# One inference step of a hybrid backbone on one core: the state-space parameter chain ahead of the modulation, and the turned tokens copied by ScalarE

## The chip, the core and the metric

The kernel runs as one program on one core of a Trainium2 chip. The metric is the device time of one execution in microseconds. The core has TensorE (matrix products into PSUM), VectorE, ScalarE and GpSimd, and SyncE (SP), which here only issues transfers. In the profile they are PE (with PEld for its weight loads), DVE, ACT, POOL and SP.

## The reference, cut to what matters

Two groups of tokens go through one layer with shared weights: 512 latent tokens and 128 context tokens, of width 1024. The modulation comes from a conditioning vector per group; the projection of the normalised and modulated input feeds three branches. One of them is a state-space scan whose coefficients are computed from small parameters that have nothing to do with the tokens.

```
mod = silu(c) @ w_ada + b_ada                        # one row per group, 6 * 1024 wide
shift1, scale1, gate1, shift2, scale2, gate2 = split(mod, 6)
h = rms(x, norm1_g) * (1 + scale1) + shift1
rq, rk, rv, rg, aq, ak, av, su, g_ret, g_att, g_ssm = split(h @ w_in)
...
# state space, per direction; u is su in 32 groups of 16 channels, 64 states each
step = exp(log_dt);  lam = a_re + 1j * a_im
a_bar = exp(lam * step)
b_bar = ((a_bar - 1) / lam) * b_c
bu = einsum('gpi,blgi->blgp', b_bar, u);  bu[edge] += a_bar * s0
xs = scan(a_bar, bu);  y = real(einsum('gop,blgp->blgo', c_c, xs))
```

Retention, attention, the merge of the three branches, and a mixture of 16 experts follow. All data are 32-bit floats.

## The kernel before, in words

Each engine runs its own program. They meet in semaphores, and in six phases whose ends all five engines wait for. This case is about the first phase: modulation, projection and state space.

**The order of the phase** is one list, `ORDER` (L443). TensorE, VectorE and ScalarE each walk through it and do their own part of every step, so a step that stands earlier in the list stands earlier on all three. Numbers in the list are tiles of the projection. The list begins with the step `modulate`, then `params` of the first half of the groups, then `su`, the projection of the state-space channels (five tiles of 128 tokens, 80 products), then `F`, the input matrices of the scan, and so on.

**Modulate.** The modulation's first four blocks of 512 columns (shift and scale) are made as rows n = 0 to 3. For each, TensorE multiplies block n of w_ada by the conditioning (L589, 16 products); VectorE copies the row out of PSUM (L1326) and adds the bias and, for the scale rows, the gain (L1329 to L1332); TensorE turns the row to columns with the matrix `sel` (L598); ScalarE copies the columns out (L1040). Between the rows the tokens are normalised and turned. `TILES_AFTER_ROW` says which tiles stand behind which row: tiles 0 and 1 behind row 1, tiles 2, 3 and 4 behind row 2. For each tile VectorE scales 128 tokens by their root mean square (L1337) into one of two buffers `XN`, TensorE turns eight 128x128 blocks with the identity matrix (L579) into two banks, and VectorE copies these into `HT` (L1354). ScalarE has made the sums of squares (L1036) at the start of its step. At the end VectorE (k = 0 to 4, L1360) and ScalarE (k = 5 to 7, L1046) multiply `HT` by the scale and add the shift in place.

**Params.** GpSimd issues 17 small transfers of parameters (L1925 to L1935) at the start. VectorE waits for all of them and copies two (L1367); TensorE turns ten blocks of 8 rows (L645) and sixteen of 16 rows (L650); VectorE copies these out (L1371, L1375) and runs a long chain of small dependent operations: two exponentials by polynomial (L1295 to L1305), the angle (L1386 to L1391), powers and quotients (`cmul`, L1309 to L1314). ScalarE gives two sines in the middle of it (L1030, L1031).

**PSUM.** The class `Bank` hands out banks in turn and counts them on both sides. Banks 0 to 3 (`vec`) are emptied by VectorE, 4 and 5 (`sca`) by ScalarE, 6 and 7 (`pro`) hold the projection. TensorE waits with `open` until the bank used four (or two) openings earlier is empty.

**Transfers.** SP issues the weight blocks of w_ada and w_in in a fixed order. Blocks 0 to 3 are the modulation's, block 4 is the projection's first. Block 3 goes into the slot of block 0 and block 4 into that of block 1, so SP waits (`w_used`) until TensorE has finished with those before it issues them, and all later issues stand behind such a wait. The three small constants `ident`, `sel` and `upper` (the triangle of the router's counts, used in a much later phase) are issued behind the first token tile and block 0, and TensorE waits for all three before its first step.

Of the kernel before, what the change touches and what calls it, by code (L numbers as in the profile page):

```python
# [9 lines left out]
ACT = mybir.ActivationFunctionType  # L10
AX = mybir.AxisListType

P = 128
# [4 lines left out]
NT = T // P  # L18
# [25 lines left out]
def build(nc, a, STOP=99):  # L44
    ctx = ExitStack()
    sem = lambda name: ctx.enter_context(nc.semaphore(name))
# [7 lines left out]
    ident = sb("ident", [P, P])  # L54
    upper = sb("upper", [P, P])
    ones = sb("ones", [P, P])
    sel = sb("sel", [P, 2, P])
# [3 lines left out]
    HT = sb("HT", [P, KD, T])  # L61
# [38 lines left out]
    XN = r.take(2, D)  # L100
# [13 lines left out]
    U = r.take(GH_, NC)  # L114
# [3 lines left out]
    V = r.take(2, 2, GPH, SC)  # L118
# [146 lines left out]


    phase = sem("phase_joined")
    consts_in = sem("consts_in")
    c_in = sem("c_in")
    x_in = [sem(f"x_tile{t}_in") for t in range(NT)]  # L270
    turned_in, modulated = sem("input_columns_ready"), sem("input_modulated")
    rows_in = sem("rows_in")
    w_in = [sem(f"w_slot{j}_loaded") for j in range(8)]
    w_used = sem("w_blocks_used")
    full_d, free_d = sem("psum_full_for_vector"), sem("psum_emptied_by_vector")
    full_a, free_a = sem("psum_full_for_scalar"), sem("psum_emptied_by_scalar")
# [141 lines left out]
    for n in range(2):  # L418
# [21 lines left out]
    LAST_ORDER = (4, 5, None, 6, 7, None, 8, 9, 10, 11)  # L440


    ORDER = (("modulate", 0), ("params", 0), ("su", 0), ("F", 0), 3, ("K", 0), 2, ("U", 0), 1, ("V", 0), 7, ("Y", 0), ("out", 0), ("params", 1), 5,  # L443
             ("F", 1), 3, ("K", 1), 1, ("U", 1), 1, ("V", 1), 10, ("Y", 1), ("out", 1))
    PARS = 17
    PROJ_TILES = 8 + 5 * NT
    assert sum(x for x in ORDER if isinstance(x, int)) == PROJ_TILES

    TILES_AFTER_ROW = ((), (0, 1), (2, 3, 4), ())
    GATES_IN_KV, GATES_IN_SCORES = (0, 0, 3), (0, 2)  # L450

    KV_ORDER = ((0, 0), (1, 3), (0, 1), (1, 2), (0, 2), (1, 1), (0, 4), (1, 4))

    FULL_A_BEFORE_RET = 4 + 2 * (8 + 3 + 4 + 4)
    FULL_A_BEFORE_LAST = FULL_A_BEFORE_RET + 2 * NT + NT + 2 * NT + NT

    block = ctx.enter_context(nc.Block())
# [3 lines left out]
    def _(sp):  # L461
# [4 lines left out]
        def load_block():  # L466
            n = n_loaded[0]
            n_loaded[0] += 1
            w, rows, c0, cols = blocks[n]
            if slot_before[n] is not None:  # L470
                sp.wait_ge(w_used, slot_before[n] + 1)
            sp.dma_start(W_SLOTS[slot_of[n]][:, 0:rows // P, 0:cols],
                         w[0:rows, c0:c0 + cols].rearrange("(k p) c -> p k c", p=P)).then_inc(w_in[slot_of[n]], 16)

        def load_x(t):
            src = a["x_sample"][0, P * t:P * (t + 1), :] if t < NS else a["x_prompt"][0]
            sp.dma_start(X[:, t, :], src).then_inc(x_in[t], 16)

        load_x(0)
        load_block()  # L480
        for t, src in ((ident, "k_ident"), (sel, "k_sel"), (upper, "k_upper")):
            sp.dma_start(t[:], a[src]).then_inc(consts_in, 16)
        for s in range(2):
            sp.dma_start(bias_row[s:s + 1], a["b_ada"].rearrange("o (n c) -> o n c", n=12)[:, 0:4, :]).then_inc(rows_in, 16)
        sp.dma_start(gain_row, a["norm1_g"].broadcast_to([P, D])).then_inc(rows_in, 16)
# [1 line left out]
            load_x(t)  # L487
        load_block()
        load_block()

        for stage, used in enumerate((FIRST_GATE_BLOCK, FIRST_GATE_BLOCK + 1, FIRST_MERGE_BLOCK, FIRST_LAST_BLOCK)):
            while n_loaded[0] < used + (2, 2, 4, 3)[stage]:
# [61 lines left out]
    def _(pe):  # L554
# [21 lines left out]
        def transposes(chan, blocks_):  # L576
            out = chan.open(pe)
            for j, src in enumerate(blocks_):
                last = nc.tensor.transpose(out[:, P * j:P * j + P], src, ident[:])  # L579
            chan.close(last)  # L580
# [47 lines left out]
        def modulate(_):  # L628
            pe.wait_ge(silu_c, 1)
            for n in range(4):  # L630
                ada_row(n)
                for t in TILES_AFTER_ROW[n]:
                    pe.wait_ge(xn_ready, t + 1)
                    for half in range(2):
                        transposes(vec, [XN[:, t % 2, P * k:P * k + P] for k in range(4 * half, 4 * half + 4)])
                ada_columns(n)
            pe.wait_ge(modulated, 2)

# [89 lines left out]
        def turn_outputs_s5(hf):  # L728
            sca.all_emptied(pe)
            Y = S[0:NC, :].rearrange("c (t f) -> c t f", t=Q)  # L730
            for kb in range(2):
                for th in range(2):
                    out = sca.open(pe)
                    for j in range(4):
                        last = nc.tensor.transpose(out[:, NC * j:NC * j + NC], Y[:, 4 * th + j, P * kb:P * kb + P], ident[0:NC, 0:NC])
                    sca.close(last)

        pe.wait_ge(consts_in, 48)
        steps = dict(params=params, modulate=modulate, su=su_rows, F=turn_F, K=lag_kernels, U=turn_U, V=chunk_inputs, Y=chunk_outputs,
                     out=turn_outputs_s5)  # L740
        for step in ORDER:
# [214 lines left out]
        for t in range(NT):  # L956
# [6 lines left out]
                last = mm(out[:, 0:NE], COLS2[:, t % 2, k, :], WR[:, k, :], start=k == 0, stop=k == KD - 1)  # L963
            vec.close(last)
        pe.wait_ge(masks_ready, 1)
        out = vec.open(pe)
        mb = MB.rearrange("p t e -> p (t e)")
        mm(out[:, 0:NE * NT], upper[:], mb, start=True, stop=True)
# [45 lines left out]
    def _(act):  # L1014
# [18 lines left out]
        def modulate(_):  # L1033
            for t in range(NT):
                act.wait_ge(x_in[t], 16)
                act_done(A(SQ, X[:, t, :], ACT.Square, accum_out=small[:, t:t + 1]))  # L1036
            act.sem_inc(sq_ready, 1)
            for n in range(4):
                src = sca.take(act)
                sca.give(A(MODC[:, n // 2, 4 * (n % 2):4 * (n % 2) + 4, :], src[:, 0:8].rearrange("p (k s) -> p k s", s=2), ACT.Copy))  # L1040
            act.wait_ge(free_a, sca.k)
            act.sem_inc(bc_ready, 1)
            act.wait_ge(turned_in, 1)
            for s, cols in enumerate((slice(0, SAMPLE), slice(SAMPLE, T))):
                for k in range(5, KD):
                    act_going(A(HT[:, k, cols], HT[:, k, cols], ACT.Identity, scale=MODC[:, 1, k, s:s + 1], bias=MODC[:, 0, k, s:s + 1]))  # L1046
            act.wait_ge(act_step, act_steps_so_far())
            act.sem_inc(modulated, 1)
# [229 lines left out]
    def _(dve):  # L1278
# [56 lines left out]
        def modulate(_):  # L1335
            def scaled(t):
                ts(XN[:, t % 2, :], X[:, t, :], small[:, 16 + t:17 + t], None, ALU.mult).then_inc(xn_ready, 1)  # L1337

            dve.wait_ge(rows_in, 48)
            for n in range(4):  # L1340
                if n >= 2:
                    dve.wait_ge(full_a, n - 1)
                mod_row(n, modrow[:, n % 2, :], bias_row[:, n, :], gain_row if n >= 2 else None)
                if n == 0:
                    dve.wait_ge(sq_ready, 1)
                    done(ts(small[:, 8:8 + NT], small[:, 0:NT], 1.0 / D, EPS, ALU.mult, ALU.add))
                    rsqrt(small[:, 16:16 + NT], small[:, 8:8 + NT], small[:, 24:24 + NT])
                    scaled(0)
                for t in TILES_AFTER_ROW[n]:
                    if t + 1 < NT:  # L1350
                        scaled(t + 1)
                    for half in range(2):
                        src = vec.take(dve)
                        vec.give(cp(HT[:, 4 * half:4 * half + 4, P * t:P * t + P], src.rearrange("p (a b) -> p a b", a=4)))  # L1354
            dve.wait_ge(free_d, vec.k)
            dve.sem_inc(turned_in, 1)
            dve.wait_ge(bc_ready, 1)
            for s, cols in enumerate((slice(0, SAMPLE), slice(SAMPLE, T))):
                for k in range(5):
                    going(ts(HT[:, k, cols], HT[:, k, cols], MODC[:, 1, k, s:s + 1], MODC[:, 0, k, s:s + 1], ALU.mult, ALU.add))  # L1360
            dve.wait_ge(dve_step, steps_so_far())
            dve.sem_inc(modulated, 1)
# [748 lines left out]
```

## Time and profile before

| what | value |
|---|---|
| median of 3 runs | 1579.87 us |
| lowest and highest | 1578.73 and 1583.36 us |
| span of the profiled execution | 1581.7 us |
| its own time beside the span | not listed |
| mean granted TensorE clock | 0.915 |
| TensorE busy with products | 1373.4 us (87%) |
| VectorE, ScalarE, GpSimd busy | 554.7, 221.4, 105.1 us |

The span runs from the first to the last instruction of one profiled execution. A timeline row has the start, the length of the group and, in brackets, how long the engine was idle ahead of it and what ended that. [...]

### The profile page before, as it was taken

How to read it: one execution, taken by the hardware profiler on the slowest of the kernel's cores; microseconds unless marked ns; L12 is line 12 of the kernel's file. 1: busy time of each engine (PE TensorE's matmuls, PEld its weight loads, DVE VectorE, ACT ScalarE, POOL GpSimd, SP SyncE). 2: the span in 40 equal slices, each digit the busy share in tenths (PEclk: the TensorE clock that was granted, in tenths of full speed). 3: DMA queues.
4: the chain of work that ended last, by engine and by line, in shares of the span. 5: the costliest groups of instructions: out<-in, count | busy, mean ns of one | idle time of the engine just before them, and what ended most of it. 6: DMA issues, size and time to landing. Idle time of an engine off the chain costs nothing. (4 is left out here: it accounts for less than half of the span.)

```text
span 1581.7 us, 12961 instructions
## 1 busy us (share of the span) xinstructions
PE 1373.4 (87%) x4958; PEld 734.0 (46%) x4958; DVE 554.7 (35%) x1225; ACT 221.4 (14%) x465; POOL 105.1 (7%) x144
## 2 busy tenths in 40 slices
PE   3779999799998799999999998997279999999970
PEld 1446466354756445555544444445234444444430
DVE  2665833557423752222212323216301111011116
ACT  1111001100153221111110001012001011011102
POOL 2031000010013200000000000000200000000011
PEclk8689976899999799999999999997579999999995
DMA  9332110111211110100111223334948988888714
GB/s 311 108 104 26 56 53 18 53 17 37 107 31 47 32 57 0 54 35 19 53 53 54 80 80 153 124 126 167 326 130 307 347 305 303 320 328 303 284 60 180
DMA packets 93634, 207.60 MB, mean 131 GB/s; under 512 B 10036, under 2 KB 11636, under 8 KB 93572
## 3 DMA queue, kind: packets, MB, share of 16 engines
q1 hardware_dynamic: 82696, 174.48, 30.6%
q0 software_dynamic: 8576, 23.95, 5.4%
q10 hardware_dynamic: 2304, 8.39, 1.3%
q8 instruction: 37, 0.61, 0.2%
q14 instruction: 21, 0.17, 0.0%
HBM read 189.03 MB, written 15.68 MB: 129 GB/s over the span
## 5 line engine op out<-in xcount | busy, mean ns | idle before, releaser
L760 PE MATMUL banks<-wring,HT 128*128 128x512 f32 x480 | 220.7, 608 | 0.8 <-ACTq L349 0.8
L603 PE MATMUL banks<-wring,HT 128*128 128x512 f32 (+1 forms) x480 | 196.5, 571 | 1.1 <-ACT REG L1070 0.5
L900 PE MATMUL banks<-wring,REG 128*128 128x512 f32 x320 | 141.6, 603 | 2.5 <-PE banks L900 1.7
L603 PEld LDWEIGHTS banks<-wring,HT 128*128 128x128 f32 x480 | 92.7, 195 | 100.5 <-issue 97.6
L760 PEld LDWEIGHTS banks<-wring,HT 128*128 128x128 f32 x480 | 88.8, 193 | 101.3 <-issue 95.2
L987 PE MATMUL banks<-REG 128*128 128x512 f32 x256 | 114.0, 598 | 12.7 <-ACT REG L1240 12.7
L1006 PE MATMUL banks<-wring,HT 128*128 128x512 f32 x256 | 114.0, 604 | 0.9 <-DVE HT L1856 0.9
L1006 PE MATMUL banks<-REG,HT 128*128 128x512 f32 x256 | 111.2, 592 | 0.0
L900 PEld LDWEIGHTS banks<-wring,REG 128*128 128x128 f32 x320 | 61.4, 193 | 82.2 <-issue 81.0
L987 PEld LDWEIGHTS banks<-REG 128*128 128x128 f32 x256 | 47.3, 190 | 69.9 <-issue 60.7
L579 PE MATMUL banks<-ident,REG 128*128 128x128 f32 x250 | 45.7, 348 | 38.5 <-DVEq L1445 16.2
L1006 PEld LDWEIGHTS banks<-wring,HT 128*128 128x128 f32 x256 | 49.6, 194 | 63.7 <-issue 62.4
L1006 PEld LDWEIGHTS banks<-REG,HT 128*128 128x128 f32 x256 | 48.6, 190 | 61.2 <-issue 61.2
L1658 DVE COPY REG<-banks 128x640 f32<-128x640 f32 (+1 forms) x40 | 28.7, 718 | 136.2 <-PE banks L847 136.2
L918 PE MATMUL banks<-wring,REG 128*128 128x512 f32 x160 | 69.0, 592 | 0.0
L1861 DVE SCALAR_TENSOR_TENSOR REG<-HT,banks 128x512 f32<-128x512 f32 x16 | 11.0, 688 | 163.0 <-ACT HT L1256 163.0
L579 PEld LDWEIGHTS banks<-ident,REG 128*128 128x128 f32 x250 | 37.4, 181 | 50.4 <-DVEq L1445 16.7
L721 PE MATMUL banks<-REG 64*80 64x128 f32 x256 | 48.5, 347 | 0.0
L918 PEld LDWEIGHTS banks<-wring,REG 128*128 128x128 f32 x160 | 30.4, 190 | 38.3 <-issue 38.0
L1136 ACT ACTIVATE REG<-banks 128x512 f32<-128x512 f32 x30 | 17.8, 595 | 215.1 <-PE banks L760 215.1
L1650 DVE TENSOR_REDUCE REG<-banks 128x1 f32<-128x640 f32 (+1 forms) x40 | 28.6, 717 | 42.0 <-PE banks L834 39.5
L996 PE MATMUL banks<-ident,HT 128*128 128x128 f32 x128 | 17.5, 282 | 29.2 <-DMA HT<-scratch_h,REG 29.2
(342 smaller groups left out, 1441.0 us busy)
## 6 DMA issues: line engine op xcount, KB each, us to landing
REG<-w_down SPq DMA_DIRECT2D x16, 2048.0 KB, 12.3
wring<-w_in SPq DMA_DIRECT2D x12, 2048.0 KB, 8.1
wring<-w_gate SPq DMA_DIRECT2D x8, 2048.0 KB, 9.9
wring<-w_up SPq DMA_DIRECT2D x8, 2048.0 KB, 16.3
REG<-w_gate SPq DMA_DIRECT2D x8, 2048.0 KB, 9.8
REG<-w_up SPq DMA_DIRECT2D x8, 2048.0 KB, 15.9
wring<-w_ada SPq DMA_DIRECT2D x7, 2048.0 KB, 15.3
HT<-w_ada SPq DMA_DIRECT2D x4, 2048.0 KB, 12.7
```

The lines of the kernel that those rows point to most:

```text
L579: last = nc.tensor.transpose(out[:, P * j:P * j + P], src, ident[:])
L603: last = mm(out[:, 0:cols], HT[:, k, P * t:P * t + P], w[:, k, 0:cols], start=k == 0, stop=k == KD - 1)
L721: last = mm(o, xin, pw, start=False, stop=d + c == 2)
L760: last = mm(chan.bank(), HT[:, k, P * (i % NT):P * (i % NT) + P], gate[1][:, k, :], start=k == 0, stop=k == KD - 1)
L900: last = mm(out, x[:, k, P * t:P * t + P], w[:, k, :], start=k == 0, stop=k == 3)
L918: last = mm(out, MERT[:, k, P * t:P * t + P], w[:, k, :], start=k == 0, stop=k == KD - 1)
L987: last = mm(banks[:, 5 + half, :], HIDT[:, b, P * k:P * k + P], WD[b][:, k, 512 * half:512 * half + 512], start=k == 0, stop=k == 3)
L996: last = nc.tensor.transpose(banks[:, k // 4, P * (k % 4):P * (k % 4) + P], ROWS2[:, b, P * k:P * k + P], ident[:])
L1006: last = mm(banks[:, bank, :], COLS2[:, b, k, :], w[b][:, k, :], start=k == 0, stop=k == KD - 1)
L1136: chan.give(A(TG[GATE_ORDER[i // NT]][:, i % NT, :], src, ACT.Tanh, scale=0.5))
L1650: V_.tensor_reduce(AMAX[:, i % 4:i % 4 + 1], flat[:, 1024 * half:1024 * half + n], AX.X, ALU.max, negate=True).then_inc(s_max, 1)
L1658: cp(PT[:, i % 2, 0:n], flat[:, 2048:2048 + n]).then_inc(pt_ready, 1)
```

## The change

`params` of the first half changes places with `modulate`. `ident` and `sel` are issued before the first tokens and weights, and `upper` after the first three weight blocks with a semaphore of its own. The turned tokens go through the two banks of ScalarE, which copies them into `HT`. VectorE, which has no copies of its own there any more, gets counts of ScalarE's banks (`TURNED_BY`, `COLUMNS_BY`) so that it doesn't overwrite a token buffer or a modulation row that TensorE still reads.

```diff
-    ORDER = (("modulate", 0), ("params", 0), ("su", 0), ("F", 0), 3, ("K", 0), ...
+    ORDER = (("params", 0), ("modulate", 0), ("su", 0), ("F", 0), 3, ("K", 0), ...
...
+    TURNED_BY = [2 * (t + 1) + sum(t > max(ts_, default=-1) for ts_ in TILES_AFTER_ROW[:3]) for t in range(NT)]
+    COLUMNS_BY = [n + 1 + 2 * sum(len(TILES_AFTER_ROW[m]) for m in range(n + 1)) for n in range(4)]
...
-    FULL_A_BEFORE_RET = 4 + 2 * (8 + 3 + 4 + 4)
+    FULL_A_BEFORE_RET = 4 + 2 * NT + 2 * (8 + 3 + 4 + 4)
...
+        for t, src in ((ident, "k_ident"), (sel, "k_sel")):
+            sp.dma_start(t[:], a[src]).then_inc(consts_in, 16)
         load_x(0)
         load_block()
-        for t, src in ((ident, "k_ident"), (sel, "k_sel"), (upper, "k_upper")):
-            sp.dma_start(t[:], a[src]).then_inc(consts_in, 16)
...
         load_block()
         load_block()
+        sp.dma_start(upper[:], a["k_upper"]).then_inc(upper_in, 16)
...
                     for half in range(2):
-                        transposes(vec, [XN[:, t % 2, P * k:P * k + P] for k in range(4 * half, 4 * half + 4)])
+                        transposes(sca, [XN[:, t % 2, P * k:P * k + P] for k in range(4 * half, 4 * half + 4)])
...
-        pe.wait_ge(consts_in, 48)
+        pe.wait_ge(consts_in, 32)
...
             for n in range(4):
+                for t in TILES_AFTER_ROW[n]:
+                    for half in range(2):
+                        src = sca.take(act)
+                        sca.give(A(HT[:, 4 * half:4 * half + 4, P * t:P * t + P], four(src), ACT.Copy))
                 src = sca.take(act)
...
-            act.wait_ge(turned_in, 1)
...
                 if n >= 2:
-                    dve.wait_ge(full_a, n - 1)
+                    dve.wait_ge(full_a, COLUMNS_BY[n - 2])
...
                 for t in TILES_AFTER_ROW[n]:
                     if t + 1 < NT:
+                        if t >= 1:
+                            dve.wait_ge(full_a, TURNED_BY[t - 1])
                         scaled(t + 1)
-                    for half in range(2):
-                        src = vec.take(dve)
-                        vec.give(cp(HT[:, 4 * half:4 * half + 4, P * t:P * t + P], src.rearrange("p (a b) -> p a b", a=4)))
-            dve.wait_ge(free_d, vec.k)
-            dve.sem_inc(turned_in, 1)
```

In the router's phase TensorE gets a wait for `upper_in` ahead of its product with the triangle.

## Rows read from the trace of the kernel before

**Rows 1.** The page's head and busy times (share of span, instructions).

```profile
span 1581.7 us, 12961 instructions
...
PE 1373.4 (87%) x4958; PEld 734.0 (46%) x4958; DVE 554.7 (35%) x1225; ACT 221.4 (14%) x465; POOL 105.1 (7%) x144
```

**Rows 2.** Waits of 0 to 64.4 us: engine, line, releaser, us in total, times, longest.

```profile
PE banks L589 <- DMA upper<-k_upper: 16.4, 1, 16.4
...
PE banks L589 <- DMA wring<-w_ada: 7.2, 1, 7.2
```

**Rows 3.** Windows of TensorE: us, PE busy, PEclk, DMA share, GB/s.

```profile
20.00:30.00 10.00, 1.08 (x12) 0.68 1.04 394
30.00:34.00 4.00, 3.75 (x17) 0.52 1.05 386
...
61.40:64.30 2.90, 2.84 (x26) 0.50 0.00 0
66.00:68.00 2.00, 2.00 (x4) 0.52 0.00 0
68.00:70.00 2.00, 2.00 (x6) 1.00 0.00 0
```

**Rows 4.** Timeline of 0 to 25 us: start, us, engine, line, operation.

```profile
10.49 0.59 POOL L1935 DMA_DIRECT2D REG<-ssm_d  x1
...
16.39 3.64 PE L589 MATMUL banks<-wring,cS 128*32 128x512 f32 x16 [16.39 <-DMA upper<-k_upper]
...
20.16 0.69 DVE L1326 COPY REG<-banks 128x512 f32<-128x512 f32 x1 [14.31 <-PE banks L589]
...
21.79 1.05 PE L598 MATMUL banks<-sel,REG 128*128 128x2 f32 x8 [1.76 <-DVEq L1333]
...
22.13 1.06 ACT L1036 ACTIVATE REG<-REG 128x1024 f32<-128x1024 f32 x1
```

**Rows 5.** Timeline of 25 to 50 us.

```profile
30.07 3.64 PE L589 MATMUL banks<-wring,cS 128*32 128x512 f32 x16 [7.23 <-DMA wring<-w_ada]
...
38.06 1.92 PE L589 MATMUL banks<-REG,cS 128*32 128x512 f32 x16
...
43.20 1.28 DVE L1354 COPY HT<-banks 128x512 f32<-128x512 f32 x2
...
43.34 1.33 PE L579 MATMUL banks<-ident,REG 128*128 128x128 f32 x8 [1.92 <-DVE REG L1337]
...
46.96 1.71 PE L598 MATMUL banks<-sel,REG 128*128 128x2 f32 x8
```

**Rows 6.** Timeline of 50 to 80 us.

```profile
56.89 3.65 DVE L1360 TENSOR_SCALAR HT<-HT,REG 128x512 f32<-128x512 f32 x10 [2.27 <-ACTq L1042]
...
60.41 1.28 ACT L1030 ACT_TABLE_LOAD   x1
60.69 0.47 DVE L1367 COPY REG<-REG 8x128 f32<-8x128 f32 x2
...
72.70 0.21 ACT L1030 ACTIVATE REG<-REG 128x16 f32<-128x16 f32 x1 [11.01 <-DVE REG L1391]
```

**Rows 7.** Timeline of TensorE, 60 to 180 us.

```profile
64.32 36.38 PE L603 MATMUL banks<-wring,HT 128*128 128x512 f32 x80
...
111.56 3.77 PE L579 MATMUL banks<-ident,REG 128*128 128x128 f32 x16 [8.10 <-DVEq L1445]
```

**Rows 8.** Timeline of VectorE, 80 to 140 us.

```profile
87.61 1.22 DVE L1309 TENSOR_TENSOR REG<-REG 128x1024 f32<-128x1024 f32 x1
...
104.18 1.22 DVE L1309 TENSOR_TENSOR REG<-REG 128x1024 f32<-128x1024 f32 x1 [9.29 <-ACTq L1057]
```

**Rows 9.** Transfers issued in 0 to 90 us: size of each, us to landing.

```profile
wring<-w_in SPq DMA_DIRECT2D x2, 2048.0 KB, 10.3
...
REG<-ssm_d POOLq DMA_DIRECT2D x1, 1.0 KB, 8.9
```

**Rows 10.** Timeline of ScalarE, 60 to 180 us.

```profile
112.71 0.60 ACT L1055 ACTIVATE REG<-banks 128x512 f32<-128x512 f32 x1 [8.62 <-PE banks L579]
```

More of the change, by code:

```diff
@@ L267, in build @@
     phase = sem("phase_joined")
-    consts_in = sem("consts_in")
+    consts_in, upper_in = sem("consts_in"), sem("triangle_in")
     c_in = sem("c_in")
     x_in = [sem(f"x_tile{t}_in") for t in range(NT)]
-    turned_in, modulated = sem("input_columns_ready"), sem("input_modulated")
+    modulated = sem("input_modulated")
     rows_in = sem("rows_in")
@@ L440, in build @@
     LAST_ORDER = (4, 5, None, 6, 7, None, 8, 9, 10, 11)
-    ORDER = (("modulate", 0), ("params", 0), ("su", 0), ("F", 0), 3, ("K", 0), 2, ("U", 0), 1, ("V", 0), 7, ("Y", 0), ("out", 0), ("params", 1), 5,
+    ORDER = (("params", 0), ("modulate", 0), ("su", 0), ("F", 0), 3, ("K", 0), 2, ("U", 0), 1, ("V", 0), 7, ("Y", 0), ("out", 0), ("params", 1), 5,
              ("F", 1), 3, ("K", 1), 1, ("U", 1), 1, ("V", 1), 10, ("Y", 1), ("out", 1))
@@ L965, in _ @@
         pe.wait_ge(masks_ready, 1)
+        pe.wait_ge(upper_in, 16)
         out = vec.open(pe)
```

## The prediction

> **What bounds the kernel now.** I read the head of the page first. TensorE is busy for 87% of the span and every other engine for a third or less [rows 1]. The change touches only the first 64 us, so I left the averages and asked what holds TensorE there: the waits of that stretch, then the timeline. TensorE has two large waits before it is first fed steadily: 16.4 us at the very start, put down to the last of the three small constants, and 7.2 us for the second block of modulation weights [rows 2]. During the second one the DMA engines are full at 394 GB/s [rows 3], so that wait is one for bandwidth.
>
> The timeline then gives the order. TensorE makes modulation row 0 from 16.39 to 20.03 us, VectorE copies it out at 20.16 after 14.31 us of doing nothing, and the four column products are over at 22.84 [rows 4]. TensorE starts row 1 at 30.07, when its weights are in [rows 5]. From there to the modulated input at 56.89 + 3.65 = 60.54 us the chain runs hand over hand between TensorE and VectorE [rows 5, 6]. Then come the parameter turns, and at 64.32 the channel projection starts, which keeps TensorE busy for 36.38 us without a gap [rows 6, 7]. The number that matters is that 64.32: from there on every wait that I see is tied to the projection or to what follows it, not to the start of the program.
>
> The parameter chain of VectorE starts at 60.69 with two copies and is over at 87.61, where the first long product of the input matrices (128x1024) begins [rows 6, 8]. That is 26.9 us of short dependent instructions of about 0.17 us, with one visit to TensorE (2.86 us busy at a clock of 0.50 [rows 3]) and one to ScalarE, whose sines start at 72.70, 12.0 us into the chain [rows 6]. Nearly all of it lies beside the 36.38 us of projection. On the path it costs only the 64.32 - 60.54 = 3.8 us ahead of the projection.
>
> **The change, part by part.** *Parameters first.* The order is one list for every engine, so on TensorE the parameter turns now stand ahead of row 0, on VectorE the whole chain stands ahead of the copy of row 0, and on ScalarE the two sines stand ahead of the squares. What starts the chain is the last of 17 parameter transfers. GpSimd issues it at 10.49 us [rows 4] and it takes 8.9 us to land [rows 9]: 19.4 us. VectorE's idle time to 20.16 therefore can't be used; the data are not there. The chain then runs 26.9 us, to 19.4 + 26.9 = 46.3 us. Only then does VectorE copy out row 0, 26.1 us later than before.
>
> TensorE meanwhile turns parameters and makes row 0 (3.64 us) until about 26 us, and stops at the columns of row 0. Row 1, though its weights land near 30 us, is queued behind them. From the copy of row 0 to the end of its columns takes 22.84 - 20.16 = 2.7 us, so row 1 starts at 49.0 instead of 30.07. The 7.2 us wait for weights is gone: it covered that much of the delay.
>
> *From row 1 to the modulated input* took 60.54 - 30.07 = 30.5 us. *ScalarE copies the turned tokens* now, in its two PSUM banks instead of VectorE's four. Each copy is 0.60 us there [rows 10] against 0.64 to 0.69 on VectorE. VectorE loses ten copies, but few are on the path [rows 5]. There the two copies of tile 2 (43.20, 1.28 us) stand between scaling tile 3 and tile 4, and tile 4's turn waits for the latter. With two banks the turns then run at ScalarE's rate: tile 3 is turned by 44.67, its second copy ends at about 45.3, tile 4 by about 46.0, and the columns of row 2 start at about 46.1 instead of 46.96: 0.8 us gained. Against it the columns of row 1 must wait for a copy of tile 1: 0.3 us lost. Net 30.0 us. Were all ten copies on the path it would be 6 us more, were all of VectorE's ten hidden and now gone some 4 us less; the path is known step by step [rows 5], so I take 0.5 with bounds of 1 us either way.
>
> *After the modulated input* the parameter turns are gone, and the projection follows at once (0.1 us). *Squares:* ScalarE starts them 12.5 us into the chain, at about 32 us, and five at 1.06 us [rows 4], some 1.3 with the read of each sum, are done near 38, long before VectorE asks at about 48. A reload of the activation table, 1.28 us where the sines bring it now [rows 6], would be hidden there too; without that cover it costs 1.28.
>
> *Small constants first.* The matrices for turning and selecting land earlier, but TensorE's first work now waits for the parameters at 19.4 us, so the 16.4 us wait becomes a 19.4 us one and the reorder is worth nothing. The 192 KB ahead of the first weights cost 0.5 us of transfer at 394 GB/s, at most that much on the parameters. [...] The wait counts of VectorE for ScalarE's banks name work that is done anyway: nothing.
>
> *Queues.* SP waits for row 0 before it issues block 3, now at about 26 us. Blocks 1 and 2 are still arriving then, and block 3 is needed behind the columns of row 2, which end 18.6 us after row 1 begins [rows 5]: near 67 us. Block 4, the projection's weights, is issued after row 1 at about 52.7 us and lands 10.3 us later [rows 9], at 63; the projection wants it at 79. Both hidden. The triangle is needed only by the router. The queue of GpSimd is unchanged.
>
> *Clock.* TensorE idles from 26 us to 48 and starts row 1 cold, as it did before (0.52 [rows 3]). The projection began cold and stayed so until just before 68 us, 3.6 us after its start, though TensorE had turned parameters for 2.86 us just ahead of it [rows 3]. Row 1, with nothing ahead of it, was as long in the cold. I take no difference; if the turns had helped, the projection's cold part grows by 2.86 us, worth half of that, 1.4 us. [...]
>
> **The sum.** Projection starts at 19.4 (last parameter) + 26.9 (chain) + 2.7 (row 0 out, columns) + 30.0 (row 1 to modulated) + 0.1 = 79.1 us, instead of 64.3: 14.8 us later. As a difference: 26.1 of later row 0, less 7.2 of weight wait, less 3.7 of parameter turns, less 0.5 of copies, is 14.7. The 26.9 us that leave the shade of the projection give nothing back there: TensorE is full until 101 us, and the first input matrices, six products of 1.22 us from 87.61 [rows 8], were ready by 95. Its next stalls hang on ScalarE emptying turned matrices (VectorE waits 9.29 us for it at 104.18 [rows 8], TensorE then 8.10 us [rows 7]), and move along unchanged. The profiled execution's span is 1581.7 us; the page gives no time of its own for what lies around it. The span is 1.8 us above the median of the runs and inside their 1578.73 to 1583.36. So 1581.7 + 14.8 = 1596.5 for a span like this one, and 1579.9 + 14.8 = 1594.7 us for the median, 0.9% slower.
>
> **Rivals.**
> *The chain fits into the weight transfers and the kernel is faster.* VectorE is idle until 20.16 and TensorE waits 7.2 us. Were the chain wholly hidden, the projection would start at 64.3 - 3.7 - 0.5 = 60.1, and the time be 1575.7. This decides once the last parameter lands before 19.4 - 14.7 = 4.7 us. It is issued at 10.49, as the last of 17 in a row, and nothing in the change touches that queue. Against the rows.
> *The delay is taken up later, and nothing changes* (1580). That needs a later wait for something tied to the start, of 14.8 us. The stalls at 104 and 111 us wait for matrices that are built only after the projection. The weights are loaded as slots come free. I see none.
> *Slower by little.* If TensorE is at full clock for rows 1 and 3 (3.64 against 1.92 us [rows 5]) and columns, 3.5 to 4.5 us come off, and the parameters might land 2 us sooner: some 6 us less, 1588.5.
> *Slower by more.* The two banks of ScalarE pace the turns (up to 6 us), or the parameters land 3 us later as they now compete differently: 1600 to 1603.
>
> **How the numbers follow.** Forecast 80%, slower by little 7%, slower by more 7%, hidden and faster 3%, taken up later 3%. The forecast's own terms give: landing of the parameters +-1.5 us, path of the copies +-1, clock -1.7 to +1.4, and the runs differ by some 2 us around their median. Together 1589 to 1600 us, which leaves out no more than 2 in 10. A change of this kernel under 0.3%, 4.7 us, can't be told from none. Slower by more than that 94%, within it 3%, faster 3%.
>
> **What would show it.** In the changed kernel's timeline: the two parameter copies of VectorE at about 19.5 us; its copy of row 0 near 46; row 1 on TensorE near 49 with a wait before it that VectorE ends, not a transfer; no wait for weights; the modulated input near 79 and the projection right behind it; the distance from the projection's start to the end of the span as before. It is wrong if the parameter copies start well before 19 us, if row 1 starts before 40, or if that last distance shrinks.

## The result and the profile after

The changed kernel took 1600.13 us (median of 4 runs, 1599.27 to 1601.09) against 1581.61 us of the kernel before, measured with it (4 runs, 1578.73 to 1585.62). The ratio is 1.0117, with a 95% interval of 1.0096 to 1.0139: 18.5 us slower, where 14.8 were forecast. The direction was right; the time lies 0.1 us above the top of the range, and the loss is a quarter larger than forecast, with 14.8 us just outside its interval (15.2 to 22.0 us). Against the forecast median of 1594.7 us the time is 5.4 us too long: 3.7 us are the larger loss, and 1.7 us are the kernel before itself, whose median was 1579.87 us when the forecast was made and 1581.61 us with one more run. The profiled run has a time of 1601.09 us and a span of 1599.3, 1.8 us apart. The span of the kernel before, 1581.7 us, lies 1.7 us below the highest of its runs, 1583.36 us, so most likely that run was the profiled one.

The page's head and busy times, as in [rows 1]:

```profile
span 1599.3 us, 12962 instructions
...
PE 1372.1 (86%) x4958; PEld 733.9 (46%) x4958; DVE 548.2 (34%) x1215; ACT 226.9 (14%) x475; POOL 105.3 (7%) x144
```

TensorE does the same work. The waits of TensorE in 0 to 90 us (engine, line, releaser, us in total, times, longest):

```profile
PE banks L601 <- DVEq L1340: 23.8, 2, 21.3
PE banks L648 <- DVEq L1373: 19.4, 1, 19.4
...
PE banks L606 <- DVEq L1366: 4.1, 1, 4.1
...
PE banks L601 <- ACT HT L1046: 0.6, 2, 0.3
```

Both waits of [rows 2] are gone, the one for the triangle and the one for the weights. In their place stand 19.4 us for the first parameter turn and 21.3 us, in one piece, until VectorE has row 0 out. The last line is new too: the column products wait for a bank of ScalarE. The timeline shows the same in order, first 0 to 30 us, then 30 to 58, then 58 to 95:

```profile
18.74 0.46 DVE L1371 COPY REG<-REG 8x128 f32<-8x128 f32 x2 [13.77 <-DMA REG<-ssm_d]
...
22.26 3.64 PE L592 MATMUL banks<-wring,cS 128*32 128x512 f32 x16
```

```profile
45.54 0.69 DVE L1333 COPY REG<-banks 128x512 f32<-128x512 f32 x1
...
47.17 1.87 PE L601 MATMUL banks<-sel,REG 128*128 128x2 f32 x8 [21.27 <-DVEq L1340]
...
48.97 3.35 PE L592 MATMUL banks<-wring,cS 128*32 128x512 f32 x16
```

```profile
67.26 1.93 PE L592 MATMUL banks<-wring,cS 128*32 128x512 f32 x16
...
73.23 3.65 DVE L1364 TENSOR_SCALAR HT<-HT,REG 128x512 f32<-128x512 f32 x10 [1.66 <-ACTq L1050]
...
76.99 18.50 PE L606 MATMUL banks<-wring,HT 128*128 128x512 f32 x36 [4.05 <-DVEq L1366]
```

The reader sees VectorE's chain begin when the last transfer (ssm_d) has landed and end 26.8 us later at 45.54 [rows 6, 8], row 1 start without a transfer in its way, and the projection start at 76.99 instead of 64.32 [rows 7]: 12.7 us later. So 12.7 us of the 17.6 us between the two spans arise here and 4.9 behind it. The prediction had named a shorter distance from the projection's start to the end as a sign of being wrong; it grew. TensorE's first stall behind the projection is unchanged (8.10 us, as in [rows 7]):

```profile
125.24 3.77 PE L582 MATMUL banks<-ident,REG 128*128 128x128 f32 x16 [8.10 <-DVEq L1449]
```

A part of the rest is at the very end. Rows from the timelines of the last 40 us, after and before, from ScalarE's last sum to VectorE's final norm:

```profile
1580.04 0.19 ACT L1277 ACTIVATION_READ_ACCUMULATOR REG<-REG 128x1 f32 x1
1583.19 0.35 SPq L547 DMA_DIRECT2D HT<-final_norm_g  x1
1586.91 0.17 DVE L1914 TENSOR_SCALAR small<-small 128x5 f32<-128x5 f32 x1 [7.99 <-DMA HT<-final_norm_g]
```

```profile
1564.64 0.19 ACT L1270 ACTIVATION_READ_ACCUMULATOR REG<-REG 128x1 f32 x1
1565.83 0.35 SPq L544 DMA_DIRECT2D HT<-final_norm_g  x1
1569.36 0.17 DVE L1910 TENSOR_SCALAR small<-small 128x5 f32<-128x5 f32 x1 [5.83 <-DMA HT<-final_norm_g]
```

Between the end of the last sum and the issue of the final gain lie 1583.19 - 1580.23 = 2.96 us, and before 1.00. This gap is called the lag below. What SyncE waited for there, after and before:

```profile
SPq L547 <- DVEq L349: 80.4, 1, 80.4
```

```profile
SPq L544 <- ACTq L349: 78.2, 1, 78.2
```

SyncE waits for five reports (one increment of a semaphore by each engine) at the end of the phase. The last was ScalarE's before, right behind its last sum. Now it is VectorE's, though VectorE's last addition ends before ScalarE's last sum. VectorE's work and its branch around the further passes of the experts (L375, not needed here) stand where they stood, 0.19 us ahead of the end of ScalarE's sum in both traces. What has grown is the time from that branch to the report. The chain that ended last, after (start, us, what; "issue" is time in which the engine waits for nothing that the profile shows):

```profile
1579.97 0.07 DVEq L375
1580.04 3.11 issue
1583.15 0.03 DVEq L349
```

and VectorE's report before, as the line's own view has it:

```profile
L349 DVEq EVENT_SEMAPHORE  x1: 21/21/21, 1565.2 to 1565.2; - x1
```

Before, the branch ended at 1564.64 and the report came at 1565.17 us, 0.53 us later. Now it is 3.11 us. Queue q14, of the kind "instruction" on the page, moved 22 packets instead of 21.

### The profile page after: what moved, and what is told of

Same layout as the page of the kernel before. It is cut to its first block and busy times, and to the rows that moved or that the text cites. A ratio compares the mean times of both kernels' runs of the same rounds, so it can differ in the third digit from the quotient of the medians.

```text
span 1599.3 us, 12962 instructions
## 1 busy us (share of the span) xinstructions
PE 1372.1 (86%) x4958; PEld 733.9 (46%) x4958; DVE 548.2 (34%) x1215; ACT 226.9 (14%) x475; POOL 105.3 (7%) x144
## 5 line engine op out<-in xcount | busy, mean ns | idle before, releaser
L724 PEld LDWEIGHTS banks<-REG 64*80 64x80 f32 x256 | 39.8, 197 | 7.4 <-issue 7.4
## 6 DMA issues: line engine op xcount, KB each, us to landing
wring<-w_ada SPq DMA_DIRECT2D x7, 2048.0 KB, 14.7
```

What stands on the lines that cost most here:

```text
L724: last = mm(o, xin, pw, start=False, stop=d + c == 2)
```

## The experiments

Thirteen runs, ordered by what they ask. Theory A in the expectations is that the place of the chain on VectorE makes the whole loss.

**The two kernels again.** No edit.

> The kernel before, unchanged, as a second measurement and a second trace. Both theories expect the ratio 1.000. What is read is the projection's start (64.3 us in the first trace) and the distance from there to the end of the span (1517.4 us in the first trace, 1522.3 in that of the changed kernel). If that distance scatters by itself, as theory A (the order costs 12.7 us at the start, and the 4.9 us behind it are scatter of the clock and of late transfers) has it, it comes out anywhere within 1515 to 1522. Theory B (the 4.9 us are a lasting effect of the change) expects 1517 to 1518 again.

Ratio 0.9997 (0.9983 to 1.0012). The second trace of the same program is not like the first. Its timeline of 15 to 65 us:

```profile
20.24 0.69 DVE L1326 COPY REG<-banks 128x512 f32<-128x512 f32 x1 [14.07 <-PE banks L589]
...
29.81 3.64 PE L589 MATMUL banks<-wring,cS 128*32 128x512 f32 x16 [6.08 <-DMA wring<-w_ada]
...
46.75 1.92 PE L589 MATMUL banks<-wring,cS 128*32 128x512 f32 x16
...
52.52 3.65 DVE L1360 TENSOR_SCALAR HT<-HT,REG 128x512 f32<-128x512 f32 x10 [1.46 <-ACTq L1042]
...
59.95 5.49 PE L603 MATMUL banks<-wring,HT 128*128 128x512 f32 x6
```

The projection starts at 59.95, 4.4 us earlier than in the first trace, with every wait where it was. Row 3 took 1.92 us here and 3.64 in the first trace; the turn of the last tile and the products of the columns were faster too (1.09 for 1.97 us, 0.95 for 1.71 and 1.05 for 1.87). The granted clock, a share of full speed, was still 1.00 there; in the first trace it was 0.50. The projection then stayed at 0.50 longer, for 6.1 us against 3.6 (windows of TensorE: us, PE busy, PEclk, which is the granted clock, DMA share, GB/s):

```profile
40.00:46.00 6.00, 3.21 (x26) 1.00 0.76 279
...
60.00:65.00 5.00, 5.00 (x7) 0.50 0.00 0
```

so that it ended only 3.1 us earlier (at 97.58 for 100.70). The distance from the projection's start to the end was 1520.2 us, against 1517.4 in the first trace and 1522.3 in that of the changed kernel: one trace of each can't carry a difference of 5 us behind the projection. Over the traces of all kernels here this distance runs from 1507.9 us (turns_between_again) to 1522.3. It had been expected at 1517 to 1518 by theory B and within 1515 to 1522 by theory A.

> The changed kernel again. Theory A: projection starts at 77 us, distance from there to the end within 1515 to 1522, over 5 rounds a ratio of 1.008 to 1.010 (12.7 to 15 us). Theory B: distance 1522 again and a ratio of 1.0115 or more (18 us).

Ratio 1.0122 (1.0101 to 1.0142), projection at 78.61, distance to the end 1521.4. The loss in full, 19 us (16.0 to 22.5), is reproduced; theory A as I had put it (12.7 to 15 us, the rest scatter) falls. By this interval at least 1.0 us of the rest is real.

**The order alone.**

```diff
-    ORDER = (("modulate", 0), ("params", 0), ("su", 0), ...
+    ORDER = (("params", 0), ("modulate", 0), ("su", 0), ...
```

> The kernel before with the order alone changed: the parameter chain ahead of the modulation, three constants and VectorE's copies as before. Theory A (the chain's place on VectorE is the whole cost): projection starts at 77.5 us, 0.5 to 1 later than in the changed kernel, ratio 1.008 to 1.010 as after_again. Rival C (ScalarE's two banks carry part of the cost): projection before 75 us.

Ratio 1.0100 (1.0075 to 1.0124): 15.8 us (11.9 to 19.6). Its timeline of 15 to 78 us:

```profile
45.35 0.69 DVE L1326 COPY REG<-banks 128x512 f32<-128x512 f32 x1
...
48.77 3.64 PE L589 MATMUL banks<-wring,cS 128*32 128x512 f32 x16
...
66.24 1.92 PE L589 MATMUL banks<-wring,cS 128*32 128x512 f32 x16
...
75.78 2.93 PE L603 MATMUL banks<-wring,HT 128*128 128x512 f32 x3 [4.06 <-DVEq L1362]
```

Row 3 took 1.92 us in this trace as in before_again, so those two can be compared: row 1 starts 48.77 - 29.81 = 19.0 us later, the projection 75.78 - 59.95 = 15.8 us later. The order carries most of the loss. It is some 3 us less than that of the whole change, though the two intervals overlap, and the projection's start lies between what theory A (77.5) and rival C (before 75) expected; neither is decided here. SyncE issued the final gain 1.00 us after the last sum.

**The order put back, the rest of the change kept.**

```diff
-    ORDER = (("params", 0), ("modulate", 0), ("su", 0), ...
+    ORDER = (("modulate", 0), ("params", 0), ("su", 0), ...
```

> The changed kernel with the order put back: small constants first and ScalarE's copies remain. Theory A: projection starts at 63.5 to 64.0 us (0.5 us gained by the copies), ratio 0.999 to 1.000. Rival C: projection at 66 us or later, ratio 1.001 or more.

Ratio 1.0012 (0.9998 to 1.0026): 1.9 us lost (-0.3 to 4.1), not 0.5 gained. The interval takes in no change, so the trace has to say where a loss lies. Its timeline of 15 to 65 us:

```profile
29.32 3.64 PE L592 MATMUL banks<-wring,cS 128*32 128x512 f32 x16 [6.14 <-DMA wring<-w_ada]
...
36.95 1.02 PE L601 MATMUL banks<-sel,REG 128*128 128x2 f32 x8 [0.34 <-ACT HT L1046]
...
46.01 1.02 PE L601 MATMUL banks<-sel,REG 128*128 128x2 f32 x8 [0.34 <-ACT HT L1046]
...
46.97 1.92 PE L592 MATMUL banks<-wring,cS 128*32 128x512 f32 x16
...
60.28 5.49 PE L606 MATMUL banks<-wring,HT 128*128 128x512 f32 x6
```

Both column products wait 0.34 us for ScalarE to empty a bank. From the end of row 1 to the start of row 3 it takes 46.97 - 32.96 = 14.0 us, with VectorE's copies 46.75 - 33.45 = 13.3 in before_again. By these two traces the copies lose 0.7 us. The final gain was issued 2.67 us after the last sum.

**Each remaining part alone.** The constants:

```diff
+        for t, src in ((ident, "k_ident"), (sel, "k_sel")):
+            sp.dma_start(t[:], a[src]).then_inc(consts_in, 16)
         load_x(0)
         load_block()
-        for t, src in ((ident, "k_ident"), (sel, "k_sel"), (upper, "k_upper")):
-            sp.dma_start(t[:], a[src]).then_inc(consts_in, 16)
...
         load_block()
         load_block()
+        sp.dma_start(upper[:], a["k_upper"]).then_inc(upper_in, 16)
```

> The kernel before with the small constants first and the triangle last, nothing else. Theory A (row 1 waits for its weights either way): projection as in the kernel before in a like clock state, 59.9 to 64.3 us, ratio 0.999 to 1.0015. In the kernels that have this edit SyncE issued the last gain 2.7 to 3.0 us after ScalarE's last sum instead of 1.0, with one instruction packet more in its queue (22 for 21). If that comes with this edit (program code of SyncE and TensorE), the lag is 2.7 to 3.0 us here and the ratio near 1.001; if it comes with ScalarE's copies, it is 1.0 here.

Ratio 0.9996 (0.9973 to 1.002), projection at 61.86, lag of the final gain 1.01 us, 21 packets. No change, as forecast, to within some 4 us; the lag rules out that the late end comes with the constants. The copies:

```diff
-                        transposes(vec, [XN[:, t % 2, P * k:P * k + P] for k in range(4 * half, 4 * half + 4)])
+                        transposes(sca, [XN[:, t % 2, P * k:P * k + P] for k in range(4 * half, 4 * half + 4)])
...
+                for t in TILES_AFTER_ROW[n]:
+                    for half in range(2):
+                        src = sca.take(act)
+                        sca.give(A(HT[:, 4 * half:4 * half + 4, P * t:P * t + P], four(src), ACT.Copy))
```

> The kernel before with the turned tokens copied by ScalarE, nothing else. My forecast had 0.5 us gained from row 1 to the modulated input; the trace of no_order suggests 0.5 to 0.8 us lost to the two banks (row 1 to row 3 took 17.65 us there, 16.94 in the second trace of the kernel before). Forecast's theory: 16.4 us; the other: 17.5 to 17.7. The late last gain (see consts_only) is here if the copies bring it. Ratio 0.9995 to 1.002.

Ratio 1.0015 (0.9989 to 1.0041), again no change within its interval. From the end of row 1 (29.11 + 3.24) to row 3 (46.35) 14.0 us, as in no_order: the loss of 0.7 us is the copies' own. The lag of the final gain is 2.76 us and there are 22 packets, so the end of the program comes with this edit and not with the constants.

**The chain cut in two.** VectorE's part of the step `su`, so far empty, takes what stands behind the sines.

```diff
             dve.wait_ge(sin_ready, hf + 1)
-            sin, cos, half_sin = SC_[4], SC_[9], SC_[5]
+            if hf:
+                powers(hf)
+
+        def powers(hf):
...
+            sin, cos, half_sin = SC_[4], SC_[9], SC_[5]
...
-        steps = dict(params=params, modulate=modulate, su=none, F=turn_F, ...
+        steps = dict(params=params, modulate=modulate, su=powers, F=turn_F, ...
```

> The changed kernel with VectorE's chain cut behind the sines: the first part (12.4 us) stays ahead of the modulation, the rest (14.2 us) goes behind it, beside the projection. Same work, other place. Theory A (what stands ahead of row 0 on VectorE sets the delay, microsecond for microsecond) expects row 0 copied out at 31 us, projection 14 us earlier than in the changed kernel, at 62 to 64 us, ratio 1.001 to 1.003. A rival, that the delay comes from TensorE's parameter turns and the wait for the last parameter, which both stay, expects it at 75 us or later and 1.009 or more.

Ratio 1.0037 (1.0012 to 1.0062): 5.8 us, where the whole change costs 18.5 to 19. Row 0 was copied out at 30.80 as expected, 14.7 us earlier than in the changed kernel; the projection started at 67.37, 9.6 and 11.2 us earlier than in its two traces. It was expected at 62 to 64 with a ratio of 1.001 to 1.003, so theory A's "microsecond for microsecond" does not hold. Timeline of 30 to 42 us:

```profile
30.80 0.69 DVE L1333 COPY REG<-banks 128x512 f32<-128x512 f32 x1 [0.53 <-ACT REG L1035]
...
34.23 3.64 PE L592 MATMUL banks<-wring,cS 128*32 128x512 f32 x16
...
36.60 0.17 DVE L1353 TENSOR_SCALAR small<-small 128x5 f32<-128x5 f32 x1 [4.29 <-ACTq L1041]
...
40.10 0.68 DVE L1333 COPY REG<-banks 128x512 f32<-128x512 f32 x1
```

What stands ahead of row 0 is given back, but not in full, since another queue comes up behind it. ScalarE begins its squares only behind the sines, with no load of the activation table between (last sine at 30.55, first square at 30.67), and ends them at 36.52. VectorE waits 4.29 us for them and gets to row 1 at 40.10, though TensorE was done at 37.87: 2.2 us. In the changed kernel the squares were hidden behind the rest of the chain, as forecast; here that cover is gone. More comes from the clock: row 2 took 3.54 us in this trace, nearly all of it at a granted clock of 0.50, and 1.92 in both of the changed kernel, at 1.00. The rival that the turns and the last parameter make the loss (75 us or later, 1.009 or more) is refuted.

**Only the turns moved.** On the kernel before: what TensorE does for the parameters goes behind the columns of row 0, VectorE's copies for it ahead of its wait for the squares.

```diff
                 ada_columns(n)
+                if n == 0:
+                    parameter_turns(0)
...
                 if n == 0:
+                    parameters_out(0)
                     dve.wait_ge(sq_ready, 1)
```

> The kernel before, with VectorE's two parameter copies, TensorE's parameter turns and their copies out put into the wait between row 0 and row 1; the chain itself stays behind the modulation. Theory A: the 3.7 us between modulated input and projection go, and nothing ahead is delayed, since all of it ends before row 1's weights land near 30 us: ratio 0.9975 to 0.9985. A rival, that the turns kept the clock of TensorE up for the projection, takes part of it back: 0.999.

> The kernel before with only the parameter turns moved between row 0 and row 1, a second time, for a narrower interval: 0.9966 the first time, where the 3.7 us that I could account for make 0.9977. I expect 0.996 to 0.9985.

Ratios 0.9966 (0.994 to 0.9992) and 0.9988 (0.9961 to 1.0015). Each lies just outside what was expected of it, one below 0.9975 and one above 0.9985. The second interval does not exclude zero, nor the rival's 0.999. Taken together as independent they give 0.9977 (0.9958 to 0.9996), 3.6 us where 3.7 were worked out. Timeline of 15 to 65 us of the first:

```profile
21.06 1.23 PE L651 MATMUL banks<-ident,REG 8*128 8x8 f32 x10
...
22.15 1.86 PE L656 MATMUL banks<-ident,REG 16*128 16x16 f32 x16
...
28.71 3.64 PE L589 MATMUL banks<-wring,cS 128*32 128x512 f32 x16 [4.70 <-DMA wring<-w_ada]
...
55.53 3.65 DVE L1367 TENSOR_SCALAR HT<-HT,REG 128x512 f32<-128x512 f32 x10 [2.27 <-ACTq L1048]
...
59.29 6.16 PE L603 MATMUL banks<-wring,HT 128*128 128x512 f32 x9 [4.05 <-DVEq L1369]
```

The turns are over at 24.0, ahead of the weights; the projection follows the modulated input at once. It is the only edit tried here that has an interval below one.

**Where the 2 us at the end come from.** First ScalarE's program made longer in both kernels, by 20 and by 108 instructions, to see whether its length decides:

```diff
         act.wait_ge(c_in, 32)
+        for _ in range(20):
+            act.sem_inc(pad, 1)
```

> The kernel before with 20 increments of a semaphore that nobody reads added to ScalarE's program, right at its start; it computes the same. The last phase ends with ScalarE's report, and SyncE then issues the load of the final gain. In the kernels with ScalarE's copies this issue comes 2.7 to 3.0 us after ScalarE's last sum instead of 1.0 us, with one packet more (22 for 21) in an instruction queue. [...] If it is something in the copies, it stays 1.0 us and 21 packets.

> The changed kernel with 108 such increments more at ScalarE's start. [...]

(No ratio: one run each.) The lags were 1.32 and 2.76 us, with 22 packets both. The length of ScalarE's program neither brings nor removes the 2 us. Before_pad has a packet more than the kernel without the 20 (22 for 21) and 0.3 us more of lag; ScalarE's own report came 0.43 us behind its branch there instead of 0.12. The report that came last in after_pad was again VectorE's. So VectorE's program was made longer, by as much as the change had shortened it, and in the kernel before by 117:

```diff
+        for _ in range(11):
+            dve.sem_inc(pad, 1)
         done(V_.memset(ones[:], 1.0))
```

> The changed kernel with 11 increments of an unread semaphore at the start of VectorE's program, which makes that program as long as before (1646 instructions for 1635); it computes the same. In the changed kernel the report that ends the last phase for SyncE is VectorE's, no longer ScalarE's, and comes late. [...]

> The kernel before with 117 such increments at the start of VectorE's program: 1763 instructions, which is 128 more than the 1635 of the changed kernel. [...]

What SyncE waited for at the end, in the one and in the other:

```profile
SPq L548 <- ACTq L350: 78.5, 1, 78.5
```

```profile
SPq L545 <- DVEq L350: 80.2, 1, 80.2
```

and the last sum and the issue of the final gain (timelines of 1560 to 1592 us), in the second with VectorE's time from branch to report:

```profile
1581.12 0.19 ACT L1278 ACTIVATION_READ_ACCUMULATOR REG<-REG 128x1 f32 x1
1582.31 0.35 SPq L548 DMA_DIRECT2D HT<-final_norm_g  x1
```

```profile
1565.33 0.19 ACT L1271 ACTIVATION_READ_ACCUMULATOR REG<-REG 128x1 f32 x1
1568.46 0.35 SPq L545 DMA_DIRECT2D HT<-final_norm_g  x1
```

```profile
1565.33 3.08 issue
```

Eleven instructions that do nothing, 1580 us earlier, bring the lag in the changed kernel from 2.96 back to 1.00 us, and 117 bring it to 2.94 in the kernel before. Which report is last changes with it in both. All fifteen traces say the same. In the eight with a lag of 1.00 to 1.32 us VectorE's report came 0.53 us behind its branch, and from the end of ScalarE's last sum to the end of the span it took 16.8 to 17.4 us. In the seven with 2.65 to 2.96 us the report came 2.8 to 3.1 us behind the branch, and the stretch to the end took 18.5 to 19.1. So the length of VectorE's program is shown as the cause, and the delay reaches the end of the span. A time can't confirm it: the one run of after_vector_pad took 1600.20 us, and runs of the changed kernel go from 1597.79 to 1603.34.

## Why the prediction missed

**The chain on VectorE: right.** Last parameter 18.74 (forecast 19.4), chain 26.80 us (26.9), row 0 out at 45.54 (46.3). Row 1 at 48.97 and 48.33 us in the two traces (49.0); the first hit owes something to luck, since row 0 came out 0.8 us early and its columns took 0.7 longer than forecast. The weight wait gone and the turns gone behind the modulation, as forecast.

**From row 0 out to row 1: 2.7 us forecast, 3.43 measured.** The trace that I took the columns from had them in 1.05 us at a granted clock of 1.00, and they took 1.87 here, as long as the columns of row 3 in that same trace at 0.50. I had written that TensorE would be cold and did not price these eight products by it. The 21 us of idling are not what makes the difference: in the second trace of the kernel before they took 1.86 us after 1.77 us of idling. The order's own part of the forecast was 15.2 us (26.1 - 7.2 - 3.7). Order_only measured 15.8, and its trace against before_again gives the same: row 1 19.0 us later, 0.5 more from there to the modulated input, 3.7 less of turns.

**From row 1 to the modulated input: 30.0 forecast, 27.9 and 30.2 measured.** The 30.5 us of the trace that I worked from included the last tile's turn, row 3 and columns at a granted clock of 0.50. In before_again the same stretch took 26.4, in order_only 26.9. As a time of the clock's state it says nothing of the change, and row 3 in 1.93 us at 1.00, where the first trace had 3.64 at 0.50, is why the projection came at 76.99 and not at the forecast 79.1. What failed is the step "*ScalarE copies the turned tokens*": net 0.5 us gained. No_order and copies_only show 0.7 lost. The bank wait that I priced once, at 0.3 us, comes at both column products; and where the earlier scaling of tile 4 did let its turn start a little sooner, the banks took that back. A miss of 1.2 us, with the wrong sign, and 0.2 us outside my bound of 1.

**Behind the projection: "move along unchanged" failed.** I looked for waits tied to the start of the program and found none, rightly. I did not ask what a shorter program does to an engine that only reports. The copies taken from VectorE shortened its program by 11 instructions. Its report at the end of the last phase came 2.6 us later, 2.92 us behind ScalarE's last sum instead of 0.35, and was then the last of the five, so that SyncE went on 1.9 us later. No row of before priced that; the sum had nothing for it. What is left of the 4.9 us behind the projection is 3 us, as much as the two traces of the kernel before differ by (1517.4 and 1520.2).

**The sum.** 15.8 (order) + 0.7 (copies) + 1.9 (VectorE's report) = 18.4 us, against 18.5 and 19.3 measured. The first is an interval of 12 to 20 us by itself, so the agreement to 0.1 is luck; that the parts add up within their intervals is what is shown. The second and third are read from traces. No_order's 1.9 and copies_only's 2.4 us fit the 2.6 that they make together, but both intervals include zero. The range itself was cut close: its four terms, added to 1594.7, reach 1600.6.

**The rivals.** The chain did not fit into the weight transfers: the last parameter landed at 18.74 and not before 4.7. Nothing of the delay was taken up later. *Slower by little* had a right mechanism with a wrong use: the clock was 1.00 at row 3 in the first trace after (1.93 us), but it was so in before_again as well (1.92 us). *Slower by more* named the two banks, with up to 6 us; they cost 0.7, and the parameters landed earlier, not 3 us later. That 1600.13 falls into this rival's 1600 to 1603 is luck. Constants and queues cost nothing, as forecast (consts_only 0.9996, with an interval of some 4 us either way). The clock's 1.4 us for the projection without the turns ahead of it, my estimate, was not seen: the granted clock stayed at 0.50 for 3.6 and 6.1 us of it before, for 5.6 and 5.0 after, for 2.9 in order_only. So in these five traces it rose from 2.9 to 6.1 us into the projection.

## What to carry to other kernels

A step that is hidden behind another engine's long work has nothing to give when it is moved ahead (here it cost 15.8 us, in order_only); what counts is what stands behind it in its own engine's queue in the new place. Ask first when its data land, and move only the part that is on the path, which here was TensorE's 3.7 us of turns (3.6 us gained over two measurements, the second of which alone would not show it). Before taking a trace's stretch as a term, look at its granted clock: the same stretch of the same program took 26.4 and 30.5 us. And when a change that should end in the first 80 us leaves 2 us at the very end, look at which engine reports last there and pad its program once, before looking for a reason in the work. Read the result in the trace, at the report: no time of a few runs would have shown it.

## What the hardware showed that was not expected

The length of VectorE's program cost 1.7 to 2.0 us on the path here, 1500 us behind the edit. The lag was 1.00 or 1.01 us in six traces that list 1601 or 1602 instructions of VectorE (1.32 in before_pad, with ScalarE's program longer) and 2.65 to 2.96 in six that list 1590, whatever the order and the constants; it was 1.00 with 1590 + 11 and 2.94 with 1601 + 117 = 1718. (The expectations count 45 more in each.) No lengths but 1590, 1601, 1602 and 1718 were tried, so nothing is shown of where other lengths change the lag.

The time is lost between a branch that passes over code and the first instruction behind it: 0.53 us in eight traces, 2.8 to 3.1 in seven. In all eight with the short time q14 moved a packet of 8192 bytes 4.0 to 4.4 us before ScalarE's last sum ended, and in none of the seven others. No run here shows what a packet held or for which engine, so why the length decides is not shown.

The other is the spread by clock. Two traces of the same program differ by 4.4 us at 60 us and by 3.1 us at 100 us, of the first 4.1 us from the last tile's turn, row 3 and the columns being at a granted clock of 1.00 or of 0.50, and the rest from row 1 starting 0.3 us earlier. The runs of the kernel before that the second group of experiments was compared with went from 1569.3 to 1583.9 us. With that, only ratios over many runs carried a few microseconds, and the traces only their own stretches.
